# Float32 feed-forward layers: seven block products in place of eight

## The diff under test

Each of the two matrix products is cut into 2 by 2 blocks and made from seven block products, with sums of blocks before and after (the Winograd form). For gate and up the blocks are halves of the 1024 features, of the 256 tokens and of the unit's 256 columns; for down they are halves of the unit's 256 hidden rows, of the tokens and of the 1024 outputs. The sums of the weights, of the activations and of the products are made by VectorE; ScalarE copies the first product out of PSUM. All gate and up units now come first, and the 11 down units behind them, with 7 down products kept open in 7 banks; the last six units are held for the ordering at the end. The activation sums (`x_sums`) lie in a stretch of the arena away from the next layer's memory keys. The split first unit of layer 3 gives way to the first and second products of two units, which need only the first token tile.

```diff
--- before.py
+++ after.py
-FFN_HELD = 3
+FFN_HELD = 6
...
-        silu_g = at(PROJ, 2, SEQ)
-        hT = at(PROJ + 512, 4, 2, SEQ)
+        x_sums = at(2048, 4, 4, P)
+        weight_sums = at(PROJ, 2, 2, 3, 4, P)
+        late_sums = at(PROJ + 3072, 3, 2, 512)
+        unit_parts = at(PROJ + 6144, 4, 2, P)
+        hidden_sums = at(PROJ + 7168, FFN_UNITS, 3, P)
+        hidden = at(ATT, FFN_UNITS, 4, P)
+        first_part = at(ATT + FFN_UNITS * 512, 2, 2, P)
+        unit_common = at(ATT + FFN_UNITS * 512 + 512, 2, P)
+        spare_flat = spare[:, :, :].rearrange("p a b -> p (a b)")
+        kept_sums = spare_flat[:, 0:3072].rearrange("p (u n) -> p u n", u=FFN_HELD)
+        out_first, out_third = [spare_flat[:, 3072 + 512 * n:3584 + 512 * n] for n in range(2)]
+        unit_silu = out_first.rearrange("p (i f) -> p i f", i=4)
+        out_common, out_second = [at(PROJ + 6144 + 512 * n, 512) for n in range(2)]
...
+        def product_banks(u):
+
+            if u % 2 == 0:
+                a, b, c, d = sco[:, 0, :], trp[:, 0, :], trp[:, 1, :], sco[:, 1, :]
+            else:
+                a, b, c, d = [lin[:, n, :] for n in range(4)]
+            both = lambda bank: bank.rearrange("p (i j f) -> p i j f", i=2, f=P)
+            return both(a), both(b)[:, 0, :, :], both(c), both(d)
+
+        out_banks = {1: trp[:, 0, :], 6: trp[:, 1, :], 5: sco[:, 0, :], 2: lin[:, 0, :], 3: lin[:, 1, :], 7: lin[:, 2, :], 4: lin[:, 3, :]}
+
+        def quarters(v):
+
+            k, n = v.shape[1], v.shape[2]
+            return [[v[:, a * k // 2:(a + 1) * k // 2, b * n // 2:(b + 1) * n // 2] for b in range(2)] for a in range(2)]
+
+        ffn_columns = []
...
                 for u in range(FFN_UNITS):
                     gate_and_up(u)
-                    if u < FFN_UNITS - FFN_HELD:
-                        down_rows(u)
...
+                tokens = [[xT[:, 4 * k:4 * k + 4, t * P:(t + 1) * P] for k in range(2)] for t in range(NT)]
+                weights = {}
+                summed = t_tokens.n
+                t_tokens.skip(4)
 
                 def gate_and_up(u):
-                    gate, up = slot(), slot()
-                    for f in range(2):
-                        if t_gu_free.due():
-                            pe.wait_ge(h_done, t_gu_free.value())
-                        for s, lo in ((gate, 0), (up, SEQ)):
-                            w = ring[:, s, :].rearrange("p (k n) -> p k n", k=KD)
-                            for k in range(KD):
-                                last = mm(sco[:, f, lo:lo + SEQ], w[:, k, f * P:(f + 1) * P], xT[:, k, :],
-                                          start=k == 0, stop=k == KD - 1)
-                            if f == 1:
-                                last.then_inc(slots_used, 1)
-                        if f == 0:
-                            last.then_inc(gu_full, 1)
-
-                def products(u, w, f, t):
-                    for n in range(2):
-                        last = mm(lin[:, 2 * t + n, :], hT[:, u % 4, f, t * P:(t + 1) * P], w[:, f, n * 512:(n + 1) * 512],
-                                  start=u + f == 0, stop=u == FFN_UNITS - 1 and f == 1)
+                    weights[u] = [ring[:, slot(), :].rearrange("p (k n) -> p k n", k=KD) for _ in range(2)]
+
+                def factors(u, n, j):
+                    (w11, third), (w21, w22) = quarters(weights[u][j])
+                    first, second, fourth = [weight_sums[:, u % 2, j, i, :, :] for i in range(3)]
+                    return {1: (w11, tokens[0][0]), 2: (w21, tokens[0][1]), 3: (w22, x_sums[:, 3, :, :]), 4: (fourth, tokens[1][1]),
+                            5: (first, x_sums[:, 0, :, :]), 6: (second, x_sums[:, 1, :, :]), 7: (third, x_sums[:, 2, :, :])}[n]
+
+                def product(u, n):
+                    a, b, c, d = product_banks(u)
+                    o = {1: a[:, 0, :, :], 2: a[:, 1, :, :], 6: b, 5: c[:, 0, :, :], 7: c[:, 1, :, :], 3: d[:, 0, :, :], 4: d[:, 1, :, :]}[n]
+                    for j in range(2):
+                        w, moving = factors(u, n, j)
+                        for k in range(4):
+                            last = mm(o[:, j, :], w[:, k, :], moving[:, k, :], start=k == 0, stop=k == 3)
+                        if n == 3:
+                            last.then_inc(slots_used, 1)
                     return last
 
-                def down_rows():
-                    return ring[:, slot(), :].rearrange("p (k n) -> p k n", k=2)
-
+                def first_product(u):
+                    if u >= 2:
+                        pe.wait_ge(unit_complete, t_complete.n + u - 1)
+                    product(u, 1).then_inc(first_products, 1)
+
+                def second_product(u):
+                    pe.wait_ge(first_copied, t_copied.n + u + 1)
+                    product(u, 2)
+
+                by_tile = second_tile is not None
+                if by_tile:
+                    for u in range(2):
+                        gate_and_up(u)
+                        first_product(u)
+                    for u in range(2):
+                        second_product(u)
+                    second_tile()
+                    await_transposes()
+                ffn_columns.append(tr_items[0])
                 for u in range(FFN_UNITS):
-                    if u == 0 and second_tile is not None:
-                        gate_and_up_by_tile()
-                    else:
-                        gate_and_up(u)
-                    if u == 0:
+                    if u == 1:
                         pe.wait_ge(proj_done, t_proj.n + 2)
                         pe.wait_ge(y_taken, t_taken.n)
-                    if u < FFN_UNITS - FFN_HELD:
-                        w = down_rows()
-                        for f in range(2):
-                            pe.wait_ge(h_done, t_h.next())
-                            for t in range(NT):
-                                last = products(u, w, f, t)
-                        last.then_inc(slots_used, 1)
+                    if not (by_tile and u < 2):
+                        gate_and_up(u)
+                        first_product(u)
+                    pe.wait_ge(weights_summed, t_weights.n + u + 1)
+                    product(u, 4)
+                    for n in (7, 5, 6):
+                        if u == 0:
+                            pe.wait_ge(tokens_summed, summed + (7, 5, 6).index(n) + 1)
+                        last = product(u, n)
+                    last.then_inc(middle_products, 1)
+                    if not (by_tile and u < 2):
+                        second_product(u)
+                    if u == 0:
+                        pe.wait_ge(tokens_summed, summed + 4)
+                    product(u, 3)
+                t_complete.skip(FFN_UNITS)
+                t_copied.skip(FFN_UNITS)
+                t_weights.skip(FFN_UNITS)
+
+                rows = {}
+
+                def part(u, n):
+                    (w11, third), (w21, w22) = quarters(rows[u])
+                    h12, h21, h22, h11 = [hidden[:, u, i, :] for i in range(4)]
+                    first, second, fourth = [hidden_sums[:, u, i, :] for i in range(3)]
+                    stationary = {1: h11, 2: h12, 3: fourth, 4: h22, 5: first, 6: second, 7: h21}[n]
+                    moving = {1: w11[:, 0, :], 2: w21[:, 0, :], 3: w22[:, 0, :], 4: kept_sums[:, u % FFN_HELD, :], 5: late_sums[:, u % 3, 0, :],
+                              6: late_sums[:, u % 3, 1, :], 7: third[:, 0, :]}[n]
+                    return mm(out_banks[n], stationary, moving, start=u == 0, stop=u == FFN_UNITS - 1)
+
                 held = range(FFN_UNITS - FFN_HELD, FFN_UNITS)
-                rows = {}
+                pe.wait_ge(unit_complete, t_complete.n - 1)
+                for u in range(FFN_UNITS):
+                    rows[u] = ring[:, slot(), :].rearrange("p (k n) -> p k n", k=2)
+                    pe.wait_ge(rows_summed, t_rows.next())
+                    if u == FFN_UNITS - 1:
+                        part(u, 1).then_inc(pe_for_act, 1)
+                        for n in (6, 5, 2, 3):
+                            part(u, n).then_inc(pe_for_vec, 1)
+                        break
+                    for n in (2, 3) if u in held else (2, 3, 7, 4):
+                        part(u, n)
+                    if u == 0:
+                        pe.wait_ge(unit_complete, t_complete.n)
+                    ins = part(u, 1)
+                    if u not in held:
+                        ins.then_inc(slots_used, 1)
+                    part(u, 6)
+                    part(u, 5).then_inc(rows_sums_used, 1)
                 for u in held:
-                    rows[u] = down_rows()
-                    for f in range(2):
-                        pe.wait_ge(h_done, t_h.next())
-                        last = products(u, rows[u], f, 0)
+                    part(u, 7).then_inc(slots_used, 1)
+                for u in held:
+                    if u == held[-2]:
+                        x_columns(0)
```

(231 more changed lines are left out.)

35 lines of the change are left out of this document (6 added, 29 removed).

## The program it belongs to

```python
D_MODEL = 1024; SEQ = 256; DEPTH = 4
D_FF = -(-8 * D_MODEL // (3 * 256)) * 256          # 2816

def swiglu(x, w_gate_up, w_down):
    g, u = jnp.split(x @ w_gate_up, 2, axis=-1)
    return (jax.nn.silu(g) * u) @ w_down

def first_block(x, mem, ...):
    for i in range(DEPTH):
        ...
        x = layer_norm(ALPHA * x + mixed, ln1_g[i], ln1_b[i])
        x = layer_norm(ALPHA * x + swiglu(x, w_gate_up[i], w_down[i]), ln2_g[i], ln2_b[i])
    return x
```

## Where the time went without the edit

| | before |
|---|---|
| median of 3 runs | 3081.91 us (3079.2 to 3096.8) |
| profiled execution: its own time / span of its trace | 3086.28 us / 3084.5 us |
| TensorE (PE) busy, share of the span | 2749.6 us, 89% |
| VectorE (DVE) busy | 672.9 us, 22% |
| ScalarE (ACT) busy | 383.5 us, 12% |
| DMA, mean over the span | 228 GB/s |
| feed-forward gate and up products (`sco`, 128x256), records | 2752, 599.7 us busy |
| granted TensorE clock, 200 to 315 us (first layer's feed-forward) | 1.00 |

### One profiled run, no edit

How to read it: one execution, slowest core, us unless ns; L and a number is a source line. 1 busy time by engine, 2 the same in 40 slices (tenths; PEclk the granted TensorE clock), 3 DMA queues, 4 the chain that set the end, 5 groups by cost and what they waited for, 6 DMA issues and landing times.

```text
span 3084.5 us, 30337 instructions
## 1 busy us (share of the span) xinstructions
PE 2749.6 (89%) x13006; PEld 1648.4 (53%) x13006; DVE 672.9 (22%) x1630; ACT 383.5 (12%) x736; POOL 60.0 (2%) x48
## 2 busy tenths in 40 slices
PE   9999999999999999999999999766666999866575
PEld 4567755677557774577757766322222657322221
DVE  2610014100140002610046512110011242210011
ACT  1400002000130001300021112100000131100000
POOL 0000000000000000000010000000000000000000
PEclk9999999999999999999999899887888999987878
DMA  8244443544434435254334066899999626899998
GB/s 308 97 156 144 151 142 117 176 162 143 157 100 167 156 114 174 80 184 150 129 121 150 1 202 228 354 421 422 421 421 412 229 86 261 354 421 421 422 421 345
DMA packets 248842, 703.23 MB, mean 228 GB/s; under 512 B 18827, under 2 KB 119689, under 8 KB 200323
## 3 DMA queue, kind: packets, MB, share of 16 engines
q1 hardware_dynamic: 247408, 699.43, 60.6%
q10 hardware_dynamic: 1299, 1.83, 0.2%
HBM read 698.33 MB, written 1.05 MB: 227 GB/s over the span
## 4 chain that ended last, share of the span: by engine, by line
PE 71%; DMA 22%; DVE 3%; SPq 2%; ACT 1%; issue 1%; DVEq 0%; ACTq 0%
PE lin L739 44%; PE sco L739 26%; DMA ring<-in_moe_w_up 5%; DMA ring<-in_moe_w_gate 4%; DMA ring<-in_moe_w_down 4%; DMA arena<-in_moe_w_down 3%; DMA spare<-in_moe_w_gate 2%; SPq L576 2%; PE trp L861 1%; DMA spare<-in_moe_w_up 1%; DVE arena L2427 1%; DMA x<-in_moe_w_up 1%; DMA spare<-in_moe_w_down 1%; DMA ring<-in_xa_wkv 0%; PE trp L949 0%
## 5 line engine op out<-in xcount | busy, mean ns | idle before, releaser
L739 PE MATMUL lin<-ring,arena 128*128 128x512 f32 (+5 forms) x2900 | 1095.6, 577 | 15.1 <-DMA ring<-in_moe_w_down 7.0
L739 PEld LDWEIGHTS lin<-ring,arena 128*128 128x128 f32 (+2 forms) x2900 | 482.8, 180 | 528.5 <-issue 509.9
L739 PE MATMUL sco<-arena,ring 128*128 128x256 f32 (+2 forms) x2900 | 617.0, 374 | 1.7 <-DVE arena L2828 1.4
L739 PEld LDWEIGHTS sco<-arena,ring 128*128 128x128 f32 x2900 | 540.0, 190 | 89.8 <-issue 17.2
L739 PE MATMUL sco<-ring,arena 128*32 128x512 f32 (+2 forms) x1380 | 304.8, 803 | 172.8 <-DMA ring<-in_moe_w_up 52.7
L739 PE MATMUL lin<-arena 128*32 128x512 f32 (+9 forms) x1840 | 271.9, 413 | 28.4 <-DMA arena<-in_moe_w_down 12.0
L739 PE MATMUL sco<-arena 128*32 128x512 f32 (+6 forms) x1160 | 219.6, 560 | 78.0 <-DMA ring<-in_moe_w_gate 28.4
L739 PEld LDWEIGHTS sco<-ring,arena 128*32 128x32 f32 (+1 forms) x1380 | 83.1, 149 | 339.4 <-issue 337.2
L2500 DVE TENSOR_TENSOR arena<-arena,sco 128x256 f32<-128x256 f32 x88 | 37.1, 421 | 820.1 <-ACT arena L1916 820.1
L739 PEld LDWEIGHTS lin<-arena 128*128 128x128 f32 (+4 forms) x1840 | 151.7, 159 | 119.1 <-issue 97.1
L739 PEld LDWEIGHTS sco<-arena 128*32 128x32 f32 (+4 forms) x1160 | 89.4, 161 | 173.1 <-issue 168.0
(11 more groups left out here) (278 smaller groups left out, 1450.9 us busy)
## 6 DMA issues: line engine op xcount, KB each, us to landing
ring<-in_w_gate_up SPq DMA_DIRECT2D x88, 1024.0 KB, 5.1
ring<-in_moe_w_up SPq DMA_DIRECT2D x87, 1024.0 KB, 26.9
ring<-in_moe_w_gate SPq DMA_DIRECT2D x75, 1024.0 KB, 27.0
arena<-in_moe_w_down SPq DMA_DIRECT2D x57, 1024.0 KB, 27.0
ring<-in_moe_w_down SPq DMA_DIRECT2D x53, 1024.0 KB, 27.0
ring<-in_w_down SPq DMA_DIRECT2D x44, 1024.0 KB, 4.9
arena<-in_moe_w_gate SPq DMA_DIRECT2D x40, 1024.0 KB, 23.0
arena<-in_moe_w_up SPq DMA_DIRECT2D x31, 1024.0 KB, 26.7
```

Source lines behind the costliest of these rows:

```text
L739: return nc.tensor.matmul(o, lhsT, rhs, start=start, stop=stop)
```

## On the chip

The edit saved 2.8% of the run time.

The changed kernel took 3002.64 us (median of 4 runs, 2986.95 to 3009.1) beside 3081.81 us before: a ratio of 0.9721, 95% interval 0.9679 to 0.9762. Timed again on another chip it took 3004.59 us beside 3088.9 us, a ratio of 0.9728 (0.9697 to 0.976), which is 84.3 us less. So the kernel is faster by 2.7 to 2.8%.

What follows compares the result with a forecast made beforehand. The prediction took TensorE to bound the feed-forward part: 3082 us before, less 95 over 44 units, plus 4 for layer entry and exit, gave 2991 us, with a range of 2970 to 3030.

Steps and rivals of the forecast that it cites:

- What bounds it: Feed-forward units: TensorE sets the time, at full granted clock; before, 13.81 us gate and up plus 6.87 us down, 20.68 together.
- The gain of 95 us: Feed-forward units: 112 records at 112 ns plus seven down products give 18.5 us, 2.2 less per unit, 95 over 44 units.
- VectorE fits, narrowly: Gate stage: about 10.9 us of VectorE work per unit beside 12.5 of TensorE; down stage: 2.8 us beside 6.0.
- Entry and exit of the layers, 4 us back: Start and end of each of the four layers: 1 us more per layer, 4 us back in all.
- The strongest way to slower: Feed-forward units: 128-column matmuls at 131 ns make 20.7 us a unit; with 6 us of VectorE waits per layer, about 3107 us.
- 3082 - 95 + 4 gives 2991 us: Whole kernel: the time before, less the feed-forward gain, plus layer entry and exit, gives the forecast time.

## Looking back

### Why the prediction came out as it did

The main cause: TensorE does seven eighths of the feed-forward columns and stays the only thing on the path. A unit of 256 hidden columns went from 13.81 us (gate and up) + 6.87 (down) = 20.68 us of matmuls to 12.51 + 6.01 = 18.52, and the four feed-forward stages from 919.25 to 824.13 us, 95.1 less. VectorE's added sums ran beside them and took nothing.

- *What bounds it.* The prediction said TensorE, at full clock, before and after. TensorE was busy for 201.9 of 201.9 us of the first changed feed-forward part, at clock 1.00.
- *The gain of 95 us.* The prediction took 112 ns for a record of 128 columns from the one split unit of the old fourth layer, and 18.5 us a unit. Measured: 111.7 ns, 18.52 us, 95.1 us. Splitting the old kernel's products into the same 128-column pieces, with nothing else changed, made its stages 20.6 us longer; leaving out an eighth of its products at full width, all but one down product in each layer's last unit, made them 110.4 us shorter, and 113.8 with those four counted. The narrow pieces take about 18 us of that (20.6 x 56 / 64), which leaves 95.8, and the additions take none.
- *VectorE fits, narrowly.* It was put at 10.9 us a gate unit beside TensorE's 12.5; the terms given (5.5 + 2.7 + 0.9 + 0.7 + 0.9) add up to 10.7. It is 9.8, mostly because differences that do not need each other overlap: two of 0.69 us take 1.29 together, the next pair starts after 1.21, and the eight of a unit take 5.0 us and not 5.5. Two more differences a unit (1.3 us) left the stages within 0.2 us, and six more (4.0 us) made VectorE the bound at 13.8 us a unit and added 40 us. The claim held, the load was put 1.1 us too high, and the margin is 2.7 us a unit.
- *Entry and exit of the layers, 4 us back.* This term was mis-sized: it is nothing. The stages shrink by 23.8 us a layer, all of 11 x 2.16, and the stages between are equal within 0.1 us.
- *The strongest way to slower.* It took 131 ns a record from another part of the old kernel, which would have eaten the whole gain. The same 128-column shape in the feed-forward part takes 111.7, so it did not come about. The 131 ns were a misreading: 42.0 us of busy time over 320 records, in 19 short pieces of which each counts its last record to the end, though the next piece has begun, and with some of them at a lower granted clock. By the starts of the pieces, 24 of these records take 2.68 us at clock 1.00, 112 ns each.
- *The step that failed: "3082 - 95 + 4 gives 2991 us".* The sum lets all of the rest stand still, and the 4 us are the entry and exit that cost nothing. The time was 3002.6 us, in the range but 11.6 above the forecast, and that it came so near is in part luck: without the 4 us it would have been 15.6. Two things moved outside the changed part. Behind the four layers and the first mixer stage (the start of the first expert layer), every kernel other than the unchanged one took 1305.3 to 1306.7 us instead of 1299.9 to 1301.4. Most of it is a stand of TensorE of 5.9 us ahead of the end of the first expert stage, with four records behind it at clock 0.50, in place of one of 2.6 or 2.7 us just behind that end. This is found in kernels that keep the old schedule as well (the old kernel with its products split, or with an eighth of them left out), so it is no cost of the block products; why it moves is open. And the mixer stage took 159.8 to 178.8 us in eight traces, in the order of its granted clock (0.93 down to 0.80); the old kernel alone has 161.4 and 178.8. A median of a few runs carries some us of that. In the first traces of the two kernels the parts close: 95.1 and 2.3 us less, 5.4 and 5.4 more, and 86.5 between the spans, after rounding.

### What to carry to other kernels

Seven block products in float32 give most of the eighth where one engine bounds the stage, if the pieces keep their price when narrow and the additions fit beside them: take the price of the narrow piece from the distance between starts (112 ns) and not from busy time over count (131 in short pieces), and count the other engine's load per unit against the new, shorter unit, from starts as well. Load that has 2.7 us of waits in a unit costs nothing until it has used them up, and then all of it. And compare by stage between fixed marks, not by total time, where one stage moves by 19 us with the granted clock: 95.1 us were exact to 0.1 in the stages and 79 to 84 in the medians.

### What the runs showed of the hardware that was not expected

- One stage with the same instructions took 159.8 to 178.8 us; TensorE's mean granted clock in it was 0.93 to 0.80. In the changed kernel a stretch of 19 us full of matmuls ran at a mean of 0.55, so most of it at the lower level of 1.2 GHz. How much low clock the stage gets, and why it differs between executions of one kernel, was not settled.
- A float32 record of 128 columns takes 111.7 ns, and of 256 columns 215.8: halving a piece costs 3.8 ns, 3.5%, and loading a new stationary matrix for each 128 columns cost no more than that.
- Two independent float32 differences of 512 elements on VectorE take 1.29 us together, though each alone is recorded with 0.69.
- TensorE stands for 5.8 to 5.9 us without a cause in the profile at the end of the first expert stage in six traces of five kernels, and for 2.6 to 2.7 us seven records later in both traces of the unchanged kernel. In all six the granted clock was 0.50 over the four records after the stand.
